# Moving the low part of a token-major tile from GpSimd to VectorE, with a reworked prefix loop around it

## The chip, the cores and the metric

One Trainium2 chip, all 8 of its cores, each running the same program on its own data. The time is the device time of the slowest core in microseconds; lower is better.

## What is computed

One layer of a hybrid encoder on a sequence of 4096 tokens with 1024 channels, float32. The part that the change touches is the gated linear attention group: keys `k` (4 heads of 64) and a decay `log_a` from a rank-16 projection, and a state that is carried from the start of the sequence.

```python
n = _rmsnorm(h, norm_w)
z = n @ w_in                                   # q, k, v, g, a_low and four conv parts
log_a = log_sigmoid(a_low @ w_alpha_up + b_alpha) / 16
# per chunk of 64 tokens: k_dec = k * exp(cum_end - cum), state = gamma * state + k_dec^T v
# each token reads the state at the end of its chunk: o = q^T state
o = _rmsnorm(o) * silu(g)
h = h + concat([o, conv part]) @ w_out
h = h + sigmoid(h @ w_ple_gate + b) * (p @ w_ple)
out = _rmsnorm(h)
```

## The kernel before

Each core owns 512 tokens (OWN) and needs the attention state that all tokens before it leave. It gets that state from a prefix of 3584 rows (PRE; rows before the sequence are zero) in reverse order, in 14 passes (NPRE) of 256 tokens (a pair of 128-token tiles, t = 0 and 1). A pass p does this:

- `keys`: the x pair, channel-major (XT), times the 272 columns of k and a_low, in three products of high and low parts (`three`: hi x hi, hi x lo, lo x hi), so that float32 precision is kept. The raw x is split by VectorE (`xt_high`, `xt_low`) into XTH and XTL.
- `keys_out` (ScalarE): k to `k_sb`, the 16 columns of a_low three times to `a_rep`, both times 1/rms (`rstd`).
- `turn_a` (TensorE transposes), `a_high` (ScalarE), `a_low` (VectorE): a_low transposed, split into aT.
- `logits` (TensorE), `logit_parts` (VectorE: z_min = min(z, 0), loga = 2 z_min - z, which is -|z|), `log_sigmoid` (ScalarE: Exp, then Ln(1 + .)), `scans` (VectorE, the cumulative sum of log_sigmoid), `decay` (ScalarE Exp to decT), `turn_decay` (TensorE), `decayed_keys` (VectorE: k times the decay, times rstd, to KD), `split_keys` (KDH, KDL).
- `outer`: the token-major x pair (high part XH by ScalarE in `x_high`; low part XL: `x_low`, t = 0 on VectorE and t = 1 on GpSimd) times the decayed keys, added up over all passes in four PSUM banks, M. `x_square` and `x_norm` on ScalarE make rstd.

Every engine runs its own list in the order written, so a waiting instruction holds all behind it. TensorE's order in pass p is: outer(p-1, 0) first half, turn_a(p), outer(p-1, 0) second half, logits(p), outer(p-1, 1), keys(p+1, 0), turn_decay(p), keys(p+1, 1). ScalarE's is: keys_out(p, 1), a_high(p), n_high and w_high where the pass has them, x_square(p+1, 0), log_sigmoid(p), x_square(p+1, 1), decay(p), x_norm(p+1), x_high(p+1, 0), keys_out(p+1, 0), x_high(p+1, 1). Beside the passes some work for the own rows runs: `own_squares` (GpSimd, passes 1 to 3), `w_high` and `w_low` of the first five weight tiles (passes 2 to 6, ScalarE and GpSimd, tiles WH and WL), `normalise` (VectorE, tile xo, passes 4 to 11), `n_high` and `n_low` (ScalarE and GpSimd, NH and NL, passes 5 to 12).

After the passes come the own 512 tokens as two further units, 14 and 15, through the same functions: keys(14, .), `turn_m` (M transposed, ScalarE makes MTH and VectorE MTL), turn_a(14), values(0), logits(14), values(1) and so on. Then the gates, the convolution, the output product and the per-layer gate, all weight products on TensorE. `psum_uses` gives each PSUM result a bank and a place in that bank's order; `fill` waits until the result before it in the bank was read. k and aT of tile t share bank 4 + t, z is in bank 6, the turned decay (`dec`) and `v0` are in bank 7. SyncE issues the loads; load_xt waits for the keys of three passes before and load_x for its outer products.

## Time and profile before

| | us |
|---|---|
| median of 3 runs (lowest to highest) | 538.0 (537.31 to 563.13) |
| profiled execution, span of the slowest core | 535.3 |
| profiled execution, spans of all 8 cores | 526.2 to 535.3 |
| end of the prefix passes in it (the last logits) | 233.2 |

The span is from a core's first instruction to its last; the profile gives no other time for that execution, and what lies around the span is read from the runs: the median is 2.7 us above it. Two runs lie within 0.7 us; the third, 563.13, is a disturbed one.

### The profile page before, as it was taken

To read this page: it belongs to the slowest core of one execution; us is meant where nothing else is said; L and a number is where in the kernel's file an instruction comes from. 1 tells how busy PE (TensorE), PEld (TensorE's weight loads), DVE (VectorE), ACT (ScalarE), POOL (GpSimd) and SP (SyncE) were. 2 spreads that over 40 slices of the span, in tenths; PEclk is the share of its full clock that TensorE was granted. 3 is DMA by queue.
4 is the path that set the end of the run, shared out by engine and by line. 5 is a ranking of instruction groups with operands and counts; after the bars stand their busy time and mean duration, and the time that the engine had idled before them with its cause. 6 is when DMAs were issued, how large, how long until landed. Compare 5 with 4: busy or idle time off the path is not lost. (4 is left out here: it accounts for less than half of the span.)

```text
span 535.3 us, 7139 instructions; the slowest of 8 cores (526.2 to 535.3 us)
## 1 busy us (share of the span) xinstructions
PE 478.4 (89%) x2760; PEld 417.0 (78%) x2760; DVE 294.0 (55%) x438; ACT 249.1 (47%) x439; POOL 215.9 (40%) x117
## 2 busy tenths in 40 slices
PE   4687769688899888899999999998999999999992
PEld 4586668577788877788989879897989888888891
DVE  3788998889898887644340520438632111105645
ACT  2573444565665664637411322187731322345463
POOL 2236893253422222325410044138564476635302
PEclk7789977899999998999999999999999999999996
DMA  7994314043444442062000122821232322323004
GB/s 191 328 318 180 150 72 197 12 189 155 158 157 158 158 158 79 2 240 80 1 0 1 40 78 80 279 86 70 85 112 80 100 98 78 119 78 101 18 1 157
DMA packets 15281, 62.12 MB, mean 116 GB/s; under 512 B 1584, under 2 KB 3856, under 8 KB 11664
## 3 DMA queue, kind: packets, MB, share of 16 engines
q1 hardware_dynamic: 15248, 61.67, 32.9%
q8 instruction: 22, 0.36, 0.3%
q14 instruction: 11, 0.09, 0.0%
HBM read 59.57 MB, written 2.10 MB: 115 GB/s over the span
## 5 line engine op out<-in xcount | busy, mean ns | idle before, releaser
L423 POOL TENSOR_TENSOR WL<-w_raw,WH 128x1024 fp32r<-128x1024 f32 x40 | 96.9, 2427 | 113.4 <-ACT WH L815 113.3
L423 POOL TENSOR_TENSOR XL<-x_raw,XH 128x1024 fp32r<-128x1024 f32 x14 | 39.3, 2808 | 104.9 <-ACT XH L815 104.9
L514 PE MATMUL bank<-NH,WH 128*128 128x512 f32 (+2 forms) x240 | 81.1, 338 | 0.6 <-issue 0.6
L516 PE MATMUL bank<-NH,WL 128*128 128x512 f32 (+2 forms) x240 | 80.4, 335 | 0.0
L515 PE MATMUL bank<-NL,WH 128*128 128x512 f32 (+2 forms) x240 | 80.2, 334 | 0.0
L514 PE MATMUL bank<-KAH,XTH 128*128 128x272 f32 x224 | 69.1, 308 | 9.1 <-POOL XTL L423 6.6
L516 PE MATMUL bank<-KAH,XTL 128*128 128x272 f32 x224 | 67.4, 301 | 0.0
L515 PE MATMUL bank<-KAL,XTH 128*128 128x272 f32 x224 | 67.4, 301 | 0.0
L815 ACT ACTIVATE WH<-w_raw 128x1024 fp32r<-128x1024 f32 x40 | 41.9, 1055 | 28.0 <-DMA w_raw<-w_tiles_dram 27.9
L514 PEld LDWEIGHTS bank<-KAH,XTH 128*128 128x128 f32 x224 | 45.4, 203 | 10.0 <-issue 9.4
L514 PEld LDWEIGHTS bank<-NH,WH 128*128 128x128 f32 x240 | 45.2, 188 | 5.9 <-issue 1.1
L516 PEld LDWEIGHTS bank<-NH,WL 128*128 128x128 f32 x240 | 45.3, 189 | 4.9
L515 PEld LDWEIGHTS bank<-NL,WH 128*128 128x128 f32 x240 | 45.4, 189 | 4.8
L514 PE MATMUL bank<-XH,KDH 128*128 128x512 f32 x112 | 47.6, 425 | 0.1
L515 PE MATMUL bank<-XL,KDH 128*128 128x512 f32 x112 | 46.2, 413 | 0.0
L516 PE MATMUL bank<-XH,KDL 128*128 128x512 f32 x112 | 46.0, 411 | 0.0
L515 PEld LDWEIGHTS bank<-KAL,XTH 128*128 128x128 f32 x224 | 45.3, 202 | 0.5
L516 PEld LDWEIGHTS bank<-KAH,XTL 128*128 128x128 f32 x224 | 45.0, 201 | 0.0
L1110 DVE TENSOR_TENSOR XTL<-xt_raw,XTH 128x1024 fp32r<-128x1024 f32 (+1 forms) x27 | 37.3, 1386 | 0.1
L876 ACT ACTIVATE loga<-loga 128x512 f32<-128x512 f32 x16 | 10.1, 633 | 48.8 <-DVE loga L1113 48.8
L828 ACT ACTIVATE squares<-x_raw 128x1024 bf16<-128x1024 f32 x28 | 29.2, 1043 | 2.5 <-issue 1.5
L571 PE MATMUL bank<-aT,wup 96*128 96x256 f32 x32 | 7.9, 330 | 25.2 <-DVE aT L1110 25.1
(176 smaller groups left out, 1073.9 us busy)
## 6 DMA issues: line engine op xcount, KB each, us to landing
w_raw<-w_tiles_dram SPq DMA_DIRECT2D x40, 512.0 KB, 3.5
x_raw<-x_pre_dram SPq DMA_DIRECT2D x13, 1024.0 KB, 4.9
xt_raw<-xt_pre_dram SPq DMA_DIRECT2D x12, 1024.0 KB, 7.3
xo<-x_own_dram SPq DMA_DIRECT2D x1, 2056.0 KB, 19.0
wv_raw<-w_v_dram SPq DMA_DIRECT2D x1, 2048.0 KB, 11.0
res<-x_own_dram SPq DMA_DIRECT2D x1, 2048.0 KB, 11.6
ka_raw<-w_ka_dram SPq DMA_DIRECT2D x4, 272.0 KB, 6.8
ka_raw<-w_ka_dram SPq DMA_DIRECT2D x1, 1088.0 KB, 6.4
```

The costliest lines, as they stand in the source:

```text
L423: pool.tensor_tensor(out_ap, raw_ap, hi_ap.bitcast(F32), ALU.subtract).then_inc(done, 1)
L514: nc.tensor.matmul(out_ap, hi, rhs_hi, start=start, stop=False)
L515: nc.tensor.matmul(out_ap, hi, rhs_lo, start=False, stop=False)
L516: return nc.tensor.matmul(out_ap, lo, rhs_hi, start=False, stop=stop)
L571: mm = nc.tensor.matmul(bank[:, f * PAIR:f * PAIR + PAIR], wup[:, f * P:f * P + P], aT[:], start=True, stop=True)
L815: return nc.scalar.activation(out_ap, in_ap, ACT.Copy, **kw)
L828: nc.scalar.activation(squares[:], x_raw[p % 3][:, t], ACT.Square, accum_out=ssq[:, t:t + 1]).then_inc(x_sq, 1)
L876: nc.scalar.activation(loga[:], loga[:], ACT.Exp).then_inc(z_exp, 1)
L1110: return nc.vector.tensor_tensor(out_ap, a, b, op)
```

## The change

Five things, all in the prefix passes and in the two own units that share their functions:

1. The low part XL of t = 1 is made by VectorE, not GpSimd. In passes 2 to 12 x_low(p+1, 0) stands between the scans and decayed_keys(p), and x_low(p+1, 1) behind the split and xt_low; xt_low(p+2, 0), which stood behind the scans, stands behind the split.
2. Both tiles' aT are turned into one use of bank 7 (before: bank 4 + t), copied and subtracted by one instruction each; turn_a waits for `a_made`, and a_rep is copied ahead of k_sb.
3. ScalarE makes |z| with Abs straight from PSUM, and Exp takes it with scale -1. VectorE's loga is gone; z_min waits for Abs.
4. rstd is applied to a_rep once and to k_sb squared (`rvar`, one more small Exp), so KD is one product of 128x512 in place of two with a scalar.
5. split_keys is one cast and one subtract over both tiles.

```diff
@@ -97,7 +97,7 @@
     for c in range(NCHAIN):
         if c == NPRE:
             order += [("q0", 4), ("q1", 5)]
-        order += [(f"k{c}{t}", 4 + t) for t in range(2)] + [(f"aT{c}{t}", 4 + t) for t in range(2)]
+        order += [(f"k{c}{t}", 4 + t) for t in range(2)] + [(f"aT{c}", 7)]
         order += [(f"z{c}", 6)]
         if c == STAT_PERIOD:
             order += [("xstat0", 6), ("xstat1", 7)]
@@ -258,11 +259,11 @@
 
         first_hi, first_lo_even, first_lo_odd = sem("first_hi"), sem("first_lo_even"), sem("first_lo_odd")
         xt_hi, xt_lo, second_lo = sem("xt_hi"), sem("xt_lo"), sem("second_lo")
-        x_hi, x_lo, x_lo1 = sem("x_hi"), sem("x_lo"), sem("x_lo1")
-        x_sq, x_ln, x_rstd, m_used, aT_hi = (sem(n) for n in ("x_sq", "x_ln", "x_rstd", "m_used", "aT_hi"))
-        z_cut, z_exp, z_ln = (sem(n) for n in ("z_cut", "z_exp", "z_ln"))
+        x_hi, x_lo = sem("x_hi"), sem("x_lo")
+        x_sq, x_ln, x_rstd, x_rvar, m_used = (sem(n) for n in ("x_sq", "x_ln", "x_rstd", "x_rvar", "m_used"))
+        a_made, aT_hi, z_abs, z_exp, z_ln = (sem(n) for n in ("a_made", "aT_hi", "z_abs", "z_exp", "z_ln"))
         scanned, cum_rest, decayed, gamma_made = (sem(n) for n in ("scanned", "cum_rest", "decayed", "gamma_made"))
-        kdec, kdec_hi, kdec_lo = sem("kdec"), sem("kdec_hi"), sem("kdec_lo")
+        kdec_hi, kdec_lo = sem("kdec_hi"), sem("kdec_lo")
 
         own_step, own_hi, own_lo, own_rstd = sem("own_step"), sem("own_hi"), sem("own_lo"), sem("own_rstd")
         n_made, n_hi, n_lo = sem("n_made"), sem("n_hi"), sem("n_lo")
@@ -439,11 +440,6 @@
                 pool.wait_ge(h_hi, m + 1)
                 low_part(HL[:, m], res[:, m], HH[:, m], h_lo)
 
-            def x_low(p):
-
-                pool.wait_ge(x_hi, 2 * p + 2)
-                low_part(XL[p % 3][:, 1], x_raw[p % 3][:, 1], XH[p % 2][:, 1], x_lo1)
-
             def own_squares(ks):
 
                 pool.wait_ge(own_loaded, 16)
@@ -463,7 +459,6 @@
                 low_part(XTL[0][:, k], xt_raw[0][:, k], XTH[0][:, k], first_lo_even)
             pool.wait_ge(xt_hi, 2)
             low_part(XTL[1][:, 4:KT], xt_raw[1][:, 4:KT], XTH[1][:, 4:KT], second_lo)
-            x_low(0)
             for p in range(NPRE):
                 if 0 < p <= STAT_PERIOD - 1:
                     own_squares(range((p - 1) * 3, min(KT, p * 3)))
@@ -471,8 +466,6 @@
                     w_low(p - RING_PERIOD)
                 if 0 <= p - NORM_PERIOD - 1 < KT:
                     n_low(p - NORM_PERIOD - 1)
-                if p + 1 < NPRE:
-                    x_low(p + 1)
             for i in range(4):
                 pool.wait_ge(wv_hi, i + 1)
                 low_part(WVL[:, 2 * i:2 * i + 2], wv_raw[:, 2 * i:2 * i + 2], WVH[:, 2 * i:2 * i + 2], wv_lo)
@@ -553,20 +546,19 @@
                 if c == 0:
                     pe.wait_ge(eye_loaded, 16)
                     pe.wait_ge(memsets, 6)
+                name = f"aT{c}"
+                bank = fill(name)
+                pe.wait_ge(a_made, 2 * c + 2)
                 for t in range(2):
-                    name = f"aT{c}{t}"
-                    bank = fill(name)
-
-                    wait_read(pe, f"k{c}{t}")
-                    done(nc.tensor.transpose(bank[0:UP, KA:KA + P], a_rep[:, t], ident[:]), name)
+                    mm = nc.tensor.transpose(bank[0:UP, t * P:t * P + P], a_rep[:, t], ident[:])
+                done(mm, name)
 
             def logits(c):
                 name = f"z{c}"
                 bank = fill(name)
                 if c == 0:
                     pe.wait_ge(up_lo, 1)
-                for t in range(2):
-                    wait_read(pe, f"aT{c}{t}")
+                wait_read(pe, f"aT{c}")
                 for f in range(2):
                     mm = nc.tensor.matmul(bank[:, f * PAIR:f * PAIR + PAIR], wup[:, f * P:f * P + P], aT[:],
                                           start=True, stop=True)
@@ -584,8 +576,8 @@
 
             def outer(p, t, fs):
 
-                pe.wait_ge(kdec_lo, 2 * p + t + 1)
-                pe.wait_ge((x_lo, x_lo1)[t], p + 1)
+                pe.wait_ge(kdec_lo, p + 1)
+                pe.wait_ge(x_lo, 2 * p + t + 1)
                 first, last = p == 0 and t == 0, p == NPRE - 1 and t == 1
                 for f in fs:
                     rows = slice(f * P, f * P + P)
@@ -831,10 +823,11 @@
                 act.wait_ge(x_sq, 2 * p + 2)
                 if p >= 2:
 
-                    wait_decayed_keys(act, p - 2)
-                nc.scalar.activation(rstd[p % 2][:], ssq[:], ACT.Ln, bias=eps[:], scale=1.0 / D_MODEL).then_inc(x_ln, 1)
+                    wait_read(act, f"k{p - 2}1")
+                nc.scalar.activation(rvar[p % 2][:], ssq[:], ACT.Ln, bias=eps[:], scale=1.0 / D_MODEL).then_inc(x_ln, 1)
                 act.wait_ge(x_ln, p + 1)
-                nc.scalar.activation(rstd[p % 2][:], rstd[p % 2][:], ACT.Exp, scale=-0.5).then_inc(x_rstd, 1)
+                nc.scalar.activation(rstd[p % 2][:], rvar[p % 2][:], ACT.Exp, scale=-0.5).then_inc(x_rstd, 1)
+                nc.scalar.activation(rvar[p % 2][:], rvar[p % 2][:], ACT.Exp, scale=-1.0).then_inc(x_rvar, 1)
 
             def x_high(p, t):
                 if p >= 2:
@@ -845,35 +838,39 @@
             def keys_out(c, t):
                 name = f"k{c}{t}"
                 bank = wait_filled(act, name)
-                if c > 0:
-
-                    wait_decayed_keys(act, c - 1)
                 if is_own(c):
-                    by = {}
+                    once, twice = {}, {}
                 else:
                     act.wait_ge(x_rstd, c + 1)
-                    by = {"scale": rstd[c % 2][:, t:t + 1]}
-                copy(k_sb[:, t], bank[:, 0:QK], **by)
+                    act.wait_ge(x_rvar, c + 1)
+                    once, twice = {"scale": rstd[c % 2][:, t:t + 1]}, {"scale": rvar[c % 2][:, t:t + 1]}
                 if c == 0 and t == 0:
                     act.wait_ge(memsets, 6)
                 if c > 0:
 
-                    wait_filled(act, f"aT{c - 1}{t}")
-                mm = copy(a_rep[:, t].rearrange("p (i r) -> p i r", r=32)[:, :, 0:RANK],
-                          bank[:, QK:KA].unsqueeze(1).broadcast_to([P, 3, RANK]), **by)
-                last_read(mm, name)
+                    wait_filled(act, f"aT{c - 1}")
+                copy(a_rep[:, t].rearrange("p (i r) -> p i r", r=32)[:, :, 0:RANK],
+                     bank[:, QK:KA].unsqueeze(1).broadcast_to([P, 3, RANK]), **once).then_inc(a_made, 1)
+                if c > 0:
+
+                    wait_decayed_keys(act, c - 1)
+                last_read(copy(k_sb[:, t], bank[:, 0:QK], **twice), name)
 
             def a_high(c):
                 if c > 0:
 
                     wait_filled(act, f"z{c - 1}")
-                for t in range(2):
-                    bank = wait_filled(act, f"aT{c}{t}")
-                    copy(aT[:, t * P:t * P + P], bank[0:UP, KA:KA + P]).then_inc(aT_hi, 1)
+                bank = wait_filled(act, f"aT{c}")
+                copy(aT[:], bank[0:UP, 0:PAIR]).then_inc(aT_hi, 1)
 
             def log_sigmoid(c):
-                wait_read(act, f"z{c}")
-                nc.scalar.activation(loga[:], loga[:], ACT.Exp).then_inc(z_exp, 1)
+                bank = wait_filled(act, f"z{c}")
+                if c > 0:
+
+                    act.wait_ge(scanned, (3 * c if c <= NPRE else 3 * NPRE + 2 * CPP * (c - NPRE)))
+                nc.scalar.activation(loga[:], bank[:].rearrange("p (f t) -> p f t", f=2), ACT.Abs).then_inc(z_abs, 1)
+                act.wait_ge(z_abs, c + 1)
+                nc.scalar.activation(loga[:], loga[:], ACT.Exp, scale=-1.0).then_inc(z_exp, 1)
                 act.wait_ge(z_exp, c + 1)
                 nc.scalar.activation(loga[:], loga[:], ACT.Ln, bias=1.0).then_inc(z_ln, 1)
 
@@ -1141,18 +1138,16 @@
                 k = slice(4 * half, 4 * half + 4)
                 tt(XTL[p % 3][:, k], xt_raw[p % 3][:, k], XTH[p % 2][:, k].bitcast(F32), ALU.subtract).then_inc(xt_lo, 1)
 
-            def x_low(p):
-
-                dve.wait_ge(x_hi, 2 * p + 1)
-                tt(XL[p % 3][:, 0], x_raw[p % 3][:, 0], XH[p % 2][:, 0].bitcast(F32), ALU.subtract).then_inc(x_lo, 1)
+            def x_low(p, t):
+
+                dve.wait_ge(x_hi, 2 * p + t + 1)
+                tt(XL[p % 3][:, t], x_raw[p % 3][:, t], XH[p % 2][:, t].bitcast(F32), ALU.subtract).then_inc(x_lo, 1)
 
             def a_low(c):
-                for t in range(2):
-                    dve.wait_ge(aT_hi, 2 * c + t + 1)
-                    cols = slice(t * P, t * P + P)
-                    name = f"aT{c}{t}"
-                    mm = tt(aT[64:UP, cols], ps[4 + t][64:UP, KA:KA + P], aT[64:UP, cols].bitcast(F32), ALU.subtract)
-                    last_read(mm, name)
+                dve.wait_ge(aT_hi, c + 1)
+                name = f"aT{c}"
+                mm = tt(aT[64:UP], ps[USES[name][0]][64:UP, 0:PAIR], aT[64:UP].bitcast(F32), ALU.subtract)
+                last_read(mm, name)
 
             def logit_parts(c):
 
@@ -1162,15 +1157,14 @@
                 if c > 0:
 
                     dve.wait_ge(decayed, c)
-                nc.vector.tensor_scalar(z_min[:], z, 0.0, 1.0, ALU.min, ALU.mult).then_inc(z_cut, 1)
-                dve.wait_ge(z_cut, c + 1)
-                mm = stt(loga[:], z_min[:], 2.0, z, ALU.mult, ALU.subtract)
-                last_read(mm, name)
+                dve.wait_ge(z_abs, c + 1)
+                last_read(nc.vector.tensor_scalar(z_min[:], z, 0.0, 1.0, ALU.min, ALU.mult), name)
 
             def scans(p):
 
 
                 dve.wait_ge(z_ln, p + 1)
+                wait_read(dve, f"z{p}")
                 here, before = cum[p % 2], cum[(p - 1) % 2]
                 if p >= 2:
                     dve.wait_ge(decayed, p - 1)
@@ -1187,6 +1181,7 @@
             def chunk_scans(c):
 
                 dve.wait_ge(z_ln, c + 1)
+                wait_read(dve, f"z{c}")
                 g = c - NPRE
                 dve.wait_ge(decayed, c - 1)
                 here = cum[c % 2]
@@ -1212,24 +1207,14 @@
                 if is_own(c):
 
                     wait_outer(dve, NPRE - 1)
-                    mm = tt(KD[c % 2][:], k_sb[:], bank[:].rearrange("p (t k) -> p t k", t=2), ALU.mult)
-                else:
-                    for t in range(2):
-                        mm = stt(KD[c % 2][:, t], k_sb[:, t], rstd[c % 2][:, t:t + 1], bank[:, t * QK:t * QK + QK],
-                                 ALU.mult, ALU.mult)
-                        if t == 0:
-                            mm.then_inc(kdec, 1)
+                mm = tt(KD[c % 2][:], k_sb[:], bank[:].rearrange("p (t k) -> p t k", t=2), ALU.mult)
                 last_read(mm, name)
 
             def split_keys(p):
-                dve.wait_ge(kdec, p + 1)
-                for t in range(2):
-                    if t == 1:
-                        wait_decayed_keys(dve, p)
-                    nc.vector.tensor_copy(KDH[p % 2][:, t], KD[p % 2][:, t]).then_inc(kdec_hi, 1)
-                for t in range(2):
-                    dve.wait_ge(kdec_hi, 2 * p + t + 1)
-                    tt(KDL[p % 2][:, t], KD[p % 2][:, t], KDH[p % 2][:, t].bitcast(F32), ALU.subtract).then_inc(kdec_lo, 1)
+                wait_decayed_keys(dve, p)
+                nc.vector.tensor_copy(KDH[p % 2][:], KD[p % 2][:]).then_inc(kdec_hi, 1)
+                dve.wait_ge(kdec_hi, p + 1)
+                tt(KDL[p % 2][:], KD[p % 2][:], KDH[p % 2][:].bitcast(F32), ALU.subtract).then_inc(kdec_lo, 1)
 
             def normalise(k):
                 dve.wait_ge(own_rstd, 1)
@@ -1343,29 +1328,32 @@
                     xt_low(1, 0)
                 logit_parts(p)
                 if p < 3:
-                    x_low(p)
+                    x_low(p, 0)
                 if 1 < p < NPRE - 2:
                     xt_high(p + 2, 0)
                     xt_high(p + 2, 1)
                 scans(p)
-                if 1 < p < NPRE - 2:
-                    xt_low(p + 2, 0)
+                if p < 3:
+                    x_low(p, 1)
+                if 1 < p < NPRE - 1:
+
+                    x_low(p + 1, 0)
                 decayed_keys(p)
                 split_keys(p)
                 if p < 2:
 
                     xt_high(p + 2, 0)
                     xt_high(p + 2, 1)
+                if p + 2 < NPRE:
                     xt_low(p + 2, 0)
-                if p + 2 < NPRE:
                     xt_low(p + 2, 1)
+                if 1 < p < NPRE - 1:
+
+                    x_low(p + 1, 1)
                 if p == STAT_PERIOD - 1:
                     split_own_sum()
                 if 0 <= p - NORM_PERIOD < KT:
                     normalise(p - NORM_PERIOD)
-                if 1 < p < NPRE - 1:
-
-                    x_low(p + 1)
             dve.wait_ge(ka_hi, KT + 1)
             tt(KAL[:], ka_raw[:], KAH[:].bitcast(F32), ALU.subtract).then_inc(ka_lo, 1)
             for half in range(2):
```

## Rows read from the trace of the kernel before

**Rows 1.** The page, part 1: busy time, share, instructions of each engine
```profile
PE 478.4 (89%) x2760; PEld 417.0 (78%) x2760; DVE 294.0 (55%) x438; ACT 249.1 (47%) x439; POOL 215.9 (40%) x117
```

**Rows 2.** Timeline of PE: logits of passes 0, 4, 7, 12, 13 (start, us, instruction)
```profile
24.15 0.48 PE L571 MATMUL bank<-aT,wup 96*128 96x256 f32 x2 [1.95 <-DVE aT L1110]
...
99.65 0.67 PE L571 MATMUL bank<-aT,wup 96*128 96x256 f32 x2 [4.18 <-DVE aT L1110]
...
146.73 0.48 PE L571 MATMUL bank<-aT,wup 96*128 96x256 f32 x2 [1.72 <-DVE aT L1110]
...
220.59 0.48 PE L571 MATMUL bank<-aT,wup 96*128 96x256 f32 x2 [1.73 <-DVE aT L1110]
...
233.18 0.40 PE L571 MATMUL bank<-aT,wup 96*128 96x256 f32 x2
```

**Rows 3.** Timeline of DVE, pass 8 to the logits of pass 9
```profile
160.54 0.49 DVE L1110 TENSOR_TENSOR aT<-bank,aT 32x128 fp32r<-32x128 f32 x2
161.69 0.69 DVE L1165 TENSOR_SCALAR z_min<-bank 128x512 f32<-128x512 f32 x1 [0.66 <-PE bank L571]
162.42 0.69 DVE L1113 SCALAR_TENSOR_TENSOR loga<-z_min,bank 128x512 f32<-128x512 f32 x1
163.03 1.29 DVE L1127 CAST XTH<-xt_raw 128x1024 fp32r<-128x1024 f32 x2
...
164.55 1.39 DVE L1184 TENSOR_TENSOR_SCAN cum<-z_min,cum,loga 128x256 f32<-128x256 f32 x2
165.85 1.20 DVE L1110 TENSOR_TENSOR XTL<-xt_raw,XTH 128x1024 fp32r<-128x1024 f32 x1
167.94 0.87 DVE L1113 SCALAR_TENSOR_TENSOR KD<-k_sb,rstd,bank 128x256 f32<-128x256 f32 x2 [0.88 <-PE bank L582]
...
169.80 1.22 DVE L1110 TENSOR_TENSOR XTL<-xt_raw,XTH 128x1024 fp32r<-128x1024 f32 x1
170.94 2.89 DVE L1113 SCALAR_TENSOR_TENSOR xo<-xo,vec,own_r 128x514 f32<-128x514 f32 x1
173.75 1.21 DVE L1110 TENSOR_TENSOR XL<-x_raw,XH 128x1024 fp32r<-128x1024 f32 x1
...
176.15 0.69 DVE L1165 TENSOR_SCALAR z_min<-bank 128x512 f32<-128x512 f32 x1 [0.66 <-PE bank L571]
```

**Rows 4.** Timeline of POOL: low parts in passes 6 and 8
```profile
131.18 2.40 POOL L423 TENSOR_TENSOR WL<-w_raw,WH 128x1024 fp32r<-128x1024 f32 x1 [2.25 <-ACT WH L815]
...
170.59 2.69 POOL L423 TENSOR_TENSOR XL<-x_raw,XH 128x1024 fp32r<-128x1024 f32 x1 [8.94 <-ACT XH L815]
```

**Rows 5.** Timeline of ACT: WH of pass 6, then pass 8 and 9
```profile
130.06 1.04 ACT L815 ACTIVATE WH<-w_raw 128x1024 fp32r<-128x1024 f32 x1
...
166.03 0.63 ACT L893 ACTIVATE decT<-cum 128x512 f32<-128x512 f32 x1 [0.55 <-DVE cum L1184]
...
166.99 1.04 ACT L815 ACTIVATE XH<-x_raw 128x1024 fp32r<-128x1024 f32 x1
...
173.87 0.63 ACT L815 ACTIVATE NH<-xo 128x514 fp32r<-128x514 f32 x1 [0.90 <-DVE xo L1113]
...
175.35 0.19 ACT L828 ACTIVATION_READ_ACCUMULATOR squares<-x_raw 128x1 f32 x1
```

**Rows 6.** Groups by shape: own-unit KD (min/median/max ns), then the prefix's table load
```profile
L1110 DVE TENSOR_TENSOR KD<-k_sb,bank x2: 677/683/689, 279.1 to 309.5; 128x512 f32<-128x512 f32 x2
...
L961 ACT ACT_TABLE_LOAD x1 | 1.3, 1283 | 0.7 <-PEq L1508 0.7
```

**Rows 7.** Timelines of PE, ACT and DVE around turn_a(14)
```profile
261.14 0.38 PE L561 MATMUL bank<-ident,a_rep 128*96 128x128 f32 x2
...
262.90 0.46 ACT L815 ACTIVATE aT<-bank 96x128 fp32r<-96x128 f32 x2
...
264.16 0.49 DVE L1110 TENSOR_TENSOR aT<-bank,aT 32x128 fp32r<-32x128 f32 x2
```

**Rows 8.** Windows: busy us of PE, PEld, DVE, ACT, POOL; PEclk; DMA
```profile
68.00:72.00 4.00, 3.76 (x17) 3.79 (x18) 4.00 (x5) 3.04 (x7) 3.67 (x2) 0.50 0.32 131
```

More of the change, by code:

```diff
@@ L219, in build @@
         rstd = [sb(f"rstd{i}", [P, 2]) for i in range(2)]
+        rvar = [sb(f"rvar{i}", [P, 2]) for i in range(2)]
         own_at = region("own_sums_region", 3 * 2080)
```

## Prediction

> **What bounds the kernel now.** I read the page first: TensorE is busy nine tenths of the span, VectorE a little over half [rows 1]. An average over unlike stages settles nothing, so the next view was TensorE's logits matmuls, one pair of them in each of the 14 passes of the prefix loop; the distance between two of them is the length of a pass [rows 2]. From pass 0 to 4 the passes take 24.15 to 99.65, 75.5 us; from 4 to 7 they take 47.1 us; from 7 to 12, 73.9 us (the one walked below is 14.46); the last takes 12.6 us. That last one has no idle time before its logits, while the steady ones have 1.7 us (released by "DVE aT"). So a pass of pure TensorE work is 12.6 us, and a steady pass is 1.85 us longer because VectorE hands aT over late.
>
> The third view, VectorE's own timeline of one such pass, shows why [rows 3]. The engine's instructions follow each other with hardly a hole: a wait of 0.66 us for the logits, 0.88 us for the turned decay, the rest is work. One row stands out: the normalise step xo takes 2.89 us for 514 columns, while z_min takes 0.69 us for 512. It starts at 170.94, GpSimd's XL (the low part of the second half of the x pair) runs from 170.59 to 173.28 [rows 4], and xo ends at 173.83, 0.55 us behind it. The two engines shut each other out here; xo's own work is about 0.6 us and 2.2 us of it are a wait for GpSimd's XL. Removing that XL attacks the right stall. What takes its place decides the case.
>
> **The change, for a steady pass.** I walk VectorE's chain from logits to logits. Before it is 161.69 to 176.15, 14.46 us [rows 3].
>
> 1. Removed stall: xo from 2.81 (start to start) to 0.6, so -2.2 us.
> 2. Added: the second x_low on VectorE, at the 1.14 us (start to start) that XTL at 169.80 takes, so +1.14. It stands behind the x_high that it needs (the copy XH of t = 1 is over long before), so it waits for nothing.
> 3. x_low(p+1, 0) now stands between the scans and decayed_keys, where XTL stood. XTL waited for nothing. The new one waits for XH of t = 0, which is queued on ScalarE behind decay and x_norm: scans end at 165.94, decT starts at 166.03, XH starts at 166.99 and ends at 168.03 [rows 5], and the extra Exp of x_norm puts about 0.1 in front of it. So XL starts 2.2 us behind the scans and decayed_keys 3.3 us behind them. Before, the XTL and the rest of the wait for the turned decay made 2.0 to 2.1 us of the same stretch (165.85 to 167.94). That is +1.2. The XTL itself moves behind the split and is counted by 2.
> 4. Logits to scans. Removed: z_min then loga on VectorE, then Exp and Ln. Now Abs on ScalarE comes first, and VectorE's z_min waits for it. Abs is priced by decT of the same 128x512, 0.63 [rows 5]. The sum of VectorE's part is unchanged if Abs can start at once: 0.70 for Abs in place of 0.72 for loga. It can't. ScalarE's queue has NH (needs xo) and the square of the next pair ahead of it: NH at 173.87, the reader of the square ends at 175.54, so 1.7 us after xo ended at 173.83 ScalarE is free. Before, this was hidden under z_min and loga. Now xo is VectorE's last instruction ahead of aT, so the logits are ready only 1.0 us behind xo's end, and Abs stands 0.7 us in ScalarE's queue. In total +0.7.
> 5. Merged instructions: two KD of this form become one of 128x512, 0.68 [rows 6]; the split saves one cast and one subtract start, and aT too. The hole between the casts' end at 164.32 and the scans at 164.55 shrinks too, as Ln is done earlier. Together between -0.1 and -0.4; I take -0.3.
>
> The sum is -2.2 + 1.14 + 1.2 + 0.7 - 0.3 = +0.5 us, a steady pass of 15.0. The merged split also makes TensorE wait about 0.9 us for KDL before the outer products; this is absorbed, since VectorE's chain is the longer one. Both big terms can be wrong by a wait of theirs, so I keep -1.0 to +1.2 per pass. Six such passes (7 to 13): +3.
>
> **Passes 4 to 7** have w_high and the weight tile's low part too. ScalarE's WH (1.04, less the 0.1 by which neighbours overlap) stands in front of Abs as well, and so lies on the path now: +0.95 more, 1.45 per pass. GpSimd's WL of 2.40 [rows 4] still locks VectorE's casts, as before. Three passes: +4.3; bounds 0 to +6 (before, part of that lock was swallowed by the wait for the decay, which has no slack left now).
>
> **Passes 0 to 4** hold GpSimd's squares of the own rows, WL and four of the XL. Each XL gone is up to 2.2 us less, each x_low on VectorE 1.2 us more, Abs 0.7 more, and the squares now come without a gap once their data is there, so they still lock most of VectorE's instructions. I take 0, between -4 and +4.
>
> **The end of the prefix.** This is the largest single new wait. All the aT turns go to bank 7, and v0 is in bank 7 too. values(0) on TensorE now must wait until a_low(14) has read aT. Before, the turns (261.14 to 261.52) were followed at once by values(0), whose work covered the rest. ScalarE copies aT at 262.90, behind the eight MTH copies, and VectorE reads it at 264.16, behind the eight MTL [rows 7]. With one copy and one subtract in place of two each the read is over at about 264.6, so TensorE stands from 261.5 to 264.7: +3.2 us, and everything behind this, values, weights, gates, output, is work of TensorE without a hole, so nothing gives it back. Bounds +2.8 to +3.6.
>
> And the clock. After the idle time that ended at 68.2 us TensorE ran at a granted clock of 0.50, its lower level of 1.2 GHz, through the window 68 to 72 [rows 8]: four microseconds at half rate lose 2 us. A hole of 3.2 us ahead of values(0) probably brings the same: +2, bounds 0 to +3. The Trainium skill, "TensorE: Matmul & The Clock Gate", Part 1, says that the clock falls to its lower level after idleness; the trace agrees in the row named. By that rule the sum is what I have; were the clock to hold, it would be 2 us lower.
>
> Other moves cost nothing I can find: a_rep ahead of k_sb lets the turns start 0.4 us earlier, but TensorE has outer products in front of them; rstd squared into k_sb costs the one extra 0.2 us Exp (counted in 3); the DMA issues keep their waits (keys filled, outer products done) and shift with them. A table load is the one unknown: Abs has no row before. A load takes 1.28 us [rows 6] and the whole prefix has a single one; two per pass would be up to 2.6 x 16 = 41 us. The Trainium skill, "ScalarE: Activation LUTs", Table sets, says that abs is a filler in every set; by it nothing is added. No row here shows an Abs.
>
> **The sum.** 0 + 4.3 + 3 + 3.2 + 2 = +12.5 us. The profiled core's span of 535.3 becomes 547.8; the median of the runs stands 2.7 above that span, so 538.0 becomes 550.5 us, +2.3%. A difference under 2% can't be told from none here (527.2 to 548.8 us).
>
> **The rivals.**
> (a) The new waits are partly swallowed: the clock doesn't fall, the early passes gain from the XL that are gone, and passes 4 to 7 cost a microsecond less each. Then 550.5 - 2 - 2 - 3 = 543.5, within 2%. For it: the first four passes are the longest, and GpSimd's XL is part of what makes them so. Against it: the steady passes have their waits from a chain that repeats, and the wait for bank 7 has no cover. 0.32.
> (b) Faster: VectorE's stall behind GpSimd was all that mattered. Then x_low(p+1, 0) finds XH ready and Abs finds ScalarE free, the steady chain is 15.0 - 2.2 - 0.7 = 12.1, and TensorE's 12.6 is the bound. Eight passes gain 1.85 to 3, three early ones 2 to 3, 24 us, less 5 at the end of the prefix: 519. It decides if XH of t = 0 is over less than 0.9 us behind the scans; by rows 5 it takes 2.1. 0.05.
> (c) The change does less than it says (the GpSimd lock moves from XL to WL, NL and the squares, which find VectorE busier), and the new waits stack: passes 4 to 7 at +2 each, early passes +4: 556. 0.12, counted with the forecast as slower.
> (d) Two table loads per pass for Abs, at 1.28 us each: 550.5 and up to 41, some 590. Against it: a load sits in the prefix once, and Exp, Ln, Copy and Square all run behind it. 0.02.
> The forecast itself, 549 to 554, has 0.49.
>
> **How the numbers follow.** Faster 0.05; within 2%: rival (a) and a little of the forecast's lower edge, 0.36; slower 0.59. The range must leave out no more than 2 in 10: from 541 (rival a with its bounds) to 557 (rival c).
>
> **What would show it.** In the changed kernel: xo at 0.6 us in a steady pass; a wait of VectorE's XL for ScalarE's XH of about 2.2 us; z_min waiting for Abs; steady passes of 15.0 us, passes 4 to 7 of about 17; one idle of TensorE of about 3.2 us ahead of values(0), its releaser VectorE's aT, and a granted clock of 0.5 behind it. Wrong would be steady passes of 12.6 (then b), any second table load in the prefix (d), or no idle ahead of values(0).

## The result and the profile after

The changed kernel takes 547.1 us (median of 4 runs, 545.8 to 548.2); the kernel before took 538.0 in the same comparison. The ratio is 1.017 (1.0146 to 1.0194): 9.1 us slower where 12.5 was forecast, inside the range, but on the near side of 2%, where the forecast held the far side likelier. Ratios here leave out runs in which one half of the chip was disturbed. The profiled execution took 545.8 us; its slowest core, core 1, spans 544.0. The mean span of the eight cores went from 531.9 to 541.3, +9.3.

The page of the changed kernel, part 1, as in [rows 1]:

```profile
PE 481.9 (89%) x2760; PEld 418.5 (77%) x2760; DVE 270.8 (50%) x378; ACT 256.9 (47%) x453; POOL 175.1 (32%) x103
```

VectorE and GpSimd are both less busy (294.0 and 215.9 before) and the kernel is slower. TensorE's logits, core 1, as in [rows 2] (start, duration, instruction, idle time ahead of it and its releaser):

```profile
22.45 0.48 PE L563 MATMUL bank<-aT,wup 96*128 96x256 f32 x2 [1.55 <-DVE aT L1107]
...
95.33 0.77 PE L563 MATMUL bank<-aT,wup 96*128 96x256 f32 x2 [3.77 <-DVE aT L1107]
...
145.75 0.47 PE L563 MATMUL bank<-aT,wup 96*128 96x256 f32 x2 [1.32 <-DVE aT L1107]
160.77 0.48 PE L563 MATMUL bank<-aT,wup 96*128 96x256 f32 x2 [1.34 <-DVE aT L1107]
...
220.84 0.47 PE L563 MATMUL bank<-aT,wup 96*128 96x256 f32 x2 [1.34 <-DVE aT L1107]
233.66 0.40 PE L563 MATMUL bank<-aT,wup 96*128 96x256 f32 x2
```

A steady pass takes 15.02 us (145.75 to 160.77, and five of them up to 220.84), where before had 14.46. The same marks on all eight cores, mean in us, say where the time came from ("13 to 14" holds the end of the prefix and the first work behind it; the hole is the time from the start of turn_a(14)'s two matmuls, which take 0.38 us together, to the start of values(0)):

| stretch | before | after | difference | forecast |
|---|---|---|---|---|
| up to the logits of pass 0 | 22.8 | 22.9 | +0.1 | 0 |
| passes 0 to 4 | 73.3 | 71.7 | -1.6 | 0 |
| passes 4 to 7 | 47.3 | 50.6 | +3.3 | +4.3 |
| passes 7 to 12 | 72.9 | 75.1 | +2.2 | +2.5 |
| pass 12 to 13 | 13.2 | 12.8 | -0.4 | +0.5 |
| logits 13 to 14 | 33.75 | 38.5 | +4.8 | +5.2 |
| of it, the hole | 0.14 | 3.50 | +3.4 | +3.2 |

That makes +8.4 of the +9.3; the other 0.9 us lies behind the last unit's logits, where the cores of the kernel before differ among themselves by 3.6 us, and wasn't followed. VectorE in pass 8, core 1, against [rows 3]:

```profile
160.20 0.42 DVE L1107 TENSOR_TENSOR aT<-bank,aT 32x256 fp32r<-32x256 f32 x1
162.49 0.69 DVE L1161 TENSOR_SCALAR z_min<-bank 128x512 f32<-128x512 f32 x1 [1.87 <-ACT loga L871]
163.22 1.29 DVE L1124 CAST XTH<-xt_raw 128x1024 fp32r<-128x1024 f32 x2
164.43 0.16 DVE L1173 COPY cum<-cum 128x2 f32<-128x2 f32 x1
164.50 1.39 DVE L1178 TENSOR_TENSOR_SCAN cum<-z_min,cum,loga 128x256 f32<-128x256 f32 x2
168.11 1.23 DVE L1107 TENSOR_TENSOR XL<-x_raw,XH 128x1024 fp32r<-128x1024 f32 x1 [2.23 <-ACT XH L807]
169.25 0.68 DVE L1107 TENSOR_TENSOR KD<-k_sb,bank 128x512 f32<-128x512 f32 x1
...
171.03 2.35 DVE L1107 TENSOR_TENSOR XTL<-xt_raw,XTH 128x1024 fp32r<-128x1024 f32 x2
173.30 1.22 DVE L1107 TENSOR_TENSOR XL<-x_raw,XH 128x1024 fp32r<-128x1024 f32 x1
174.44 0.75 DVE L1110 SCALAR_TENSOR_TENSOR xo<-xo,vec,own_r 128x514 f32<-128x514 f32 x1
175.22 0.42 DVE L1107 TENSOR_TENSOR aT<-bank,aT 32x256 fp32r<-32x256 f32 x1
177.51 0.69 DVE L1161 TENSOR_SCALAR z_min<-bank 128x512 f32<-128x512 f32 x1 [1.87 <-ACT loga L871]
```

The stall in xo is gone (2.89 to 0.75). A new wait stands between the scans and KD, 2.23 us of XL for ScalarE's XH, where KD alone waited 0.88 before; and z_min, which waited 0.66 us for the logits, now waits 1.87 for Abs. ScalarE in the same pass, against [rows 5]:

```profile
165.98 0.63 ACT L890 ACTIVATE decT<-cum 128x512 f32<-128x512 f32 x1 [1.25 <-DVE cum L1178]
...
167.03 1.04 ACT L807 ACTIVATE XH<-x_raw 128x1024 fp32r<-128x1024 f32 x1
...
175.22 0.63 ACT L807 ACTIVATE NH<-xo 128x514 fp32r<-128x514 f32 x1 [1.70 <-DVE xo L1110]
...
176.71 0.19 ACT L820 ACTIVATION_READ_ACCUMULATOR squares<-x_raw 128x1 f32 x1
176.80 0.58 ACT L871 ACTIVATE loga<-bank 128x512 f32<-128x512 f32 x1
```

XH is queued behind decT, and Abs (0.58 us) behind NH and the square of the next pair, whose reader ends at 176.9. The end of the prefix on TensorE, against [rows 7]:

```profile
261.62 0.38 PE L553 MATMUL bank<-ident,a_rep 128*96 128x128 f32 x2
...
265.12 0.50 PE L507 MATMUL bank<-WVH,NH 128*128 128x512 f32 x1 [3.12 <-DVE aT L1107]
```

Behind it the granted clock fell, as in [rows 8] (window; busy us of PE, PEld, DVE, ACT, POOL; PEclk; DMA share and GB/s):

```profile
267.00:269.00 2.00, 2.00 (x6) 1.61 (x5) 0.00 (x0) 0.00 (x0) 2.00 (x2) 0.50 0.00 0
```

In three of the eight cores nothing was lost (logits 13 to 14 in 37.1 us, which is the hole alone); in the others it was 38.7 to 39.9. The idle time was the same 3.12 us in all eight.

### The profile page after: what moved, and what is told of

Its sections match the earlier page's. It is cut to its first block and busy times, and to the rows that moved or that the text cites. A ratio compares the mean times of both kernels' runs of the same rounds, so it can differ in the third digit from the quotient of the medians.

```text
span 544.0 us, 7119 instructions; the slowest of 8 cores (537.9 to 544.0 us)
## 1 busy us (share of the span) xinstructions
PE 481.9 (89%) x2760; PEld 418.5 (77%) x2760; DVE 270.8 (50%) x378; ACT 256.9 (47%) x453; POOL 175.1 (32%) x103
## 5 line engine op out<-in xcount | busy, mean ns | idle before, releaser
L1107 DVE TENSOR_TENSOR XL<-x_raw,XH 128x1024 fp32r<-128x1024 f32 x28 | 35.7, 1276 | 26.8 <-ACT XH L807 26.7
L424 POOL TENSOR_TENSOR NL<-xo,NH 128x514 fp32r<-128x514 f32 x8 | 11.4, 1419 | 80.6 <-ACT NH L807 80.6
L1107 DVE TENSOR_TENSOR XTL<-xt_raw,XTH 128x1024 fp32r<-128x1024 f32 (+1 forms) x27 | 34.6, 1317 | 0.1
L507 PEld LDWEIGHTS bank<-XH,KDH 128*128 128x128 f32 x112 | 21.9, 195 | 11.7 <-DVE KDL L1107 8.3
## 6 DMA issues: line engine op xcount, KB each, us to landing
w_raw<-w_tiles_dram SPq DMA_DIRECT2D x40, 512.0 KB, 3.6
```

The costliest lines, as they stand in the source:

```text
L424: pool.tensor_tensor(out_ap, raw_ap, hi_ap.bitcast(F32), ALU.subtract).then_inc(done, 1)
L507: nc.tensor.matmul(out_ap, hi, rhs_hi, start=start, stop=False)
L1107: return nc.vector.tensor_tensor(out_ap, a, b, op)
```

## Experiments

The waits that the change brought were taken away one by one, and the move of XL and the rest (the rework, items 2 to 5 of the change and the new places on VectorE) were each taken alone. The single items of the rework were not. Stretches are those of the table above. A figure for a stretch is the mean of the cores whose granted clock was 0.95 or more on the average of the span; where it isn't, this is said.

### The last turn in another bank

```
-        order += ... + [(f"aT{c}", 7)]
+        order += ... + [(f"aT{c}", 4 if c == NPRE else 7)]
```

> The changed kernel, with aT of the first own unit (14) in bank 4 in place of bank 7; all else stays. Theory (the aT turn and v0 in one bank make TensorE stand): the 3.4 us between turn_a(14) and values(0) falls to 0.14, and the stretch at the lower clock behind it (1.4 us on average over the cores) goes too, so 4.8 us less than the changed kernel: 547.1 becomes 542.3, and nothing before pass 13 moves. Rival (the hole is paid anyway, since ScalarE and VectorE are late for the logits of unit 14): the idle time moves to the logits of unit 14, and the time stays at 546 to 547.

Measured: 540.9 us, ratio 1.0068 (1.0026 to 1.0109). TensorE of core 1 at the same place:

```profile
262.94 0.38 PE L553 MATMUL bank<-ident,a_rep 128*96 128x128 f32 x2
263.08 0.48 PE L507 MATMUL bank<-WVH,NH 128*128 128x512 f32 x1
```

The hole is gone (0.14 from start to start), logits 13 to 14 take 33.7 again, and on the mean of all eight cores the passes stay at 50.7 and 75.1 (four of them had a mean clock of 0.915 to 0.920). The wait for bank 7 with the clock behind it is worth 4.8 us on the mean core, and the ratio falls from 1.017 to 1.007.

### VectorE's order of before put back

```
                 scans(p)
-                if 1 < p < NPRE - 1:
-                    x_low(p + 1, 0)
+                if 1 < p < NPRE - 2:
+                    xt_low(p + 2, 0)
                 decayed_keys(p)
                 split_keys(p)
+                if 1 < p < NPRE - 1:
+                    x_low(p + 1, 0)
```

> The changed kernel, with VectorE's xt_low(p+2, 0) back between the scans and decayed_keys in passes 2 to 11, and x_low(p+1, 0) behind the split in passes 2 to 12. Theory (x_low waits for ScalarE's XH ahead of decayed_keys): KD starts 2.1 us behind the scans and not 3.3, a steady pass falls from 15.0 to 13.8, ten passes at 1.2 each: 547.1 becomes 535. Rival (the passes are held by ScalarE's queue, with Abs in it, and VectorE's place for XL doesn't matter): passes stay at 15.0, the wait moves to another instruction, and the time stays at 545 to 547.

Measured: 533.2 us, ratio 0.9927 (0.9898 to 0.9956): faster than both kernels. On the two cores with a clock of 0.966 a steady pass takes 13.31 us, passes 4 to 7 take 44.3 and passes 0 to 4 68.5; the other six had 0.907 to 0.922 and steady passes of 14.14. The hole stays 3.5. VectorE of core 0:

```profile
155.56 0.69 DVE L1107 TENSOR_TENSOR KD<-k_sb,bank 128x512 f32<-128x512 f32 x1 [0.53 <-PE bank L574]
...
157.35 1.22 DVE L1107 TENSOR_TENSOR XL<-x_raw,XH 128x1024 fp32r<-128x1024 f32 x1
```

XL stands behind the split now and waits for nothing. The order was worth 1.7 us of every steady pass; the theory had 1.2.

### ScalarE: Abs ahead of everything late

```
+                if 0 < p < NPRE - 1:
+                    x_square(p + 1, 0)
+                log_sigmoid(p)
                 if 0 <= p - NORM_PERIOD - 1 < KT:
                     n_high(...)
                 ...
                     w_high(p - RING_PERIOD)
-                if 0 < p < NPRE - 1:
-                    x_square(p + 1, 0)
-                log_sigmoid(p)
```

> The changed kernel, with ScalarE's n_high and w_high moved behind log_sigmoid (the square of the next pair stays ahead of it). Theory (Abs stands behind NH, WH and the square): the square runs before the logits are ready, Abs starts at once; passes 7 to 12 fall by 0.7 to 14.3 each, the three passes with WH by 1.0 to 1.7; 3.6 + 4 in sum: 547.1 becomes 539.5. Rival (Abs isn't what VectorE is late for, since the casts and the scans behind it would then wait for another thing): passes stay within 0.2 of 15.0 and the time at 546.

Measured: 549.5 us, ratio 1.0233 (1.0201 to 1.0265), 0.6% slower than the changed kernel: a miss. A steady pass is 15.64. VectorE of core 0, then GpSimd of the same core:

```profile
176.31 0.69 DVE L1161 TENSOR_SCALAR z_min<-bank 128x512 f32<-128x512 f32 x1 [1.39 <-ACT loga L871]
...
178.24 1.27 DVE L1173 COPY cum<-cum 128x2 f32<-128x2 f32 x1
```

```profile
178.10 1.38 POOL L424 TENSOR_TENSOR NL<-xo,NH 128x514 fp32r<-128x514 f32 x1 [14.26 <-ACT NH L807]
```

The wait for Abs fell by 0.48 (0.7 was expected). But NH is later, so GpSimd's NL starts later, and the copy of two columns, 0.16 us in the changed kernel, takes 1.27 and ends with NL: +1.11. The two make +0.63, and the pass grew by 0.62. Passes 5 and 6, which have WH, fell by 1.4 each as expected; pass 4 grew by 1.6, which wasn't followed.

### ScalarE: only the square ahead

The same edit with n_high and w_high left where they were, so that NL doesn't move.

> The changed kernel, with only the square of the next pair moved, ahead of n_high and w_high on ScalarE: it fills the idle time in front of NH, and NH, WH stay ahead of log_sigmoid, so GpSimd's NL and WL start where they did. Theory (Abs late by 0.5 us, by 1.5 in a pass with WH; the loss of the kernel with NH behind Ln came from NL, which then met VectorE's copy of the sums): steady passes fall by 0.5 to 14.5, passes 4 to 7 by 1.0 each, VectorE's copy of the sums stays at 0.2 us: 547.1 becomes 541.5. Rival (anything that makes Abs earlier is lost again at the next wait): passes stay at 15.0 and the time at 547.

Measured: 543.8 us, ratio 1.0079 (1.0051 to 1.0106). VectorE of core 0:

```profile
174.39 0.69 DVE L1161 TENSOR_SCALAR z_min<-bank 128x512 f32<-128x512 f32 x1 [1.39 <-ACT loga L871]
```

The steady pass is 14.54, as expected: 0.48 of the 1.87 was the square's place. NH's place is worth nothing: z_min waits the same 1.39 with NH ahead of Abs here and behind it in the experiment above. What is left is mostly the wait for the logits (0.66 in [rows 3]) and Abs itself (0.58). Passes 4 to 7 fell by 0.6 in all where 1.0 each was expected. In pass 6 of core 0 the wait for Abs did fall by 1.04, from 2.82 to 1.78:

```profile
128.67 0.69 DVE L1161 TENSOR_SCALAR z_min<-bank 128x512 f32<-128x512 f32 x1 [1.78 <-ACT loga L871]
129.39 3.40 DVE L1124 CAST XTH<-xt_raw 128x1024 fp32r<-128x1024 f32 x2
```

But the two casts behind it, 2.40 us in the changed kernel, take 3.40, as they start that much earlier under GpSimd's WL: the microsecond went from the wait into the lock, and the rival held in these passes.

### The move alone

The kernel before, with x_low(p, 1) on VectorE and nothing of the rework (loga, order, splits and banks as they were):

```
                 scans(p)
+                if p < 3:
+                    x_low(p, 1)
...
-                    x_low(p + 1)
+                    x_low(p + 1, 0)
+                    x_low(p + 1, 1)
```

> The kernel before, with one edit: the low part of t = 1 is made by VectorE, right behind that of t = 0 at the end of a pass (in passes 0 to 2 behind the scans), and by GpSimd no more. No other part of the rework. Theory (the move in itself pays; the waits of the rework ate it): xo falls from 2.8 to 0.7, XL adds 1.14; a steady pass goes from 14.45 to 13.4, nine passes gain about 1 us each, the early ones 0 to 1: 538.0 becomes 529, between 526 and 532. Rival (VectorE is the busy engine of the prefix, and 14 more instructions of 1.2 us on it are the cost of the change): passes grow by 1.1 us, 538.0 becomes 550.

Measured: 531.8 us, ratio 0.9893 (0.9835 to 0.995). VectorE of core 0:

```profile
143.82 0.75 DVE L1105 SCALAR_TENSOR_TENSOR xo<-xo,vec,own_r 128x514 f32<-128x514 f32 x1
144.49 2.36 DVE L1102 TENSOR_TENSOR XL<-x_raw,XH 128x1024 fp32r<-128x1024 f32 x2
```

The pass is 13.46, passes 4 to 7 are 42.5 and passes 0 to 4 68.2. VectorE's second XL costs 1.14 and the freed xo gives 2.1: the move alone is a gain. (Six cores ended at 513 to 520 us in the profiled execution, two at a clock of 0.91 at 527 and 529; the last section comes back to that.)

### The rework alone

The changed kernel, with the low part of the second half back on GpSimd (x_lo1 and the pool function of before put back). The rework here holds the new place of x_low(p+1, 0) too.

> The changed kernel, with one part undone: the low part of t = 1 is made by GpSimd again, as in the kernel before (outer waits for it as it did there); all the rework stays. Theory (the rework costs, and the move took a part of that back): VectorE loses the 1.14 us of one XL and gets back 2.1 us of standing behind GpSimd's XL, so a steady pass goes from 15.0 to 16.0 and the time from 547 to 556. Rival (the move is what made the change slow): a steady pass falls to 13.9 and the time to 537.

Measured: 561.8 us, ratio 1.0435 (1.0393 to 1.0476); the steady pass is 16.09 as expected, the total is 5.8 above. The stretches are means of all eight cores, whose clock was 0.933 to 0.956. VectorE, then GpSimd of core 0:

```profile
164.44 4.56 DVE L1115 TENSOR_TENSOR XTL<-xt_raw,XTH 128x1024 fp32r<-128x1024 f32 x2
168.92 0.74 DVE L1118 SCALAR_TENSOR_TENSOR xo<-xo,vec,own_r 128x514 f32<-128x514 f32 x1
```

```profile
164.86 3.06 POOL L424 TENSOR_TENSOR XL<-x_raw,XH 128x1024 fp32r<-128x1024 f32 x1 [9.25 <-ACT XH L815]
```

GpSimd's XL now meets the two XTL (4.56 in place of 2.35) and not xo. The lock follows whatever VectorE has at that time. The four corners, in us (the kernel's time is the median of its own runs):

| | passes 0 to 4 | 4 to 7 | a steady pass | kernel |
|---|---|---|---|---|
| before | 73.3 | 47.3 | 14.46 | 538.0 |
| move alone | 68.2 | 42.5 | 13.46 | 531.8 |
| rework alone | 77.6 | 53.8 | 16.09 | 561.8 |
| both (the change) | 71.7 | 50.6 | 15.02 | 547.1 |

The move is worth 1.0 to 1.07 us per steady pass and 5 to 6 in passes 0 to 4, with or without the rework; the rework costs 1.6 per steady pass either way. The order experiment says of what: with VectorE's order of before, the rest of the rework has steady passes of 13.31 beside the move's 13.46, and passes 4 to 7 of 44.3 beside 42.5. So VectorE's order is all of the 1.6; what the rest of the rework costs is 1.8 us in passes 4 to 7, and the hole.

### The remedies together

Bank and order of the first two experiments in one kernel:

> The changed kernel with two of its placements mended together: aT of unit 14 in bank 4, and x_low(p+1, 0) behind the split with xt_low(p+2, 0) ahead of decayed_keys. Theory (the two waits lie in different stretches and add up): 5.5 and 13 us less, 547.1 becomes 528.5. Rival (with shorter passes the first unit's wait was hidden behind later work): it is no faster than the kernel with the order alone, 533.

Measured: 528.2 us (522.9 to 535.1), ratio 0.975 (0.9689 to 0.9811); a steady pass of 13.31, no hole. The two add up. With the square ahead too:

> All three placements mended: bank 4, the VectorE order, and ScalarE's square ahead of NH and WH. Theory: steady passes of 12.8, close to the 12.6 of TensorE's own work, passes 4 to 7 of 13.8; 5.5 us less than the kernel with the first two, so 523 to 525, faster than the kernel before by 2.5% and than before with the move alone. Rival (TensorE's clock and its own order hold the pass at 13.3 once VectorE is no longer late): 528, no different from the kernel with two.

Measured: 529.3 us, ratio 0.9724 (0.9664 to 0.9784). The pass is 13.31 again and not 12.8: the theory missed and the rival's number held, though not for the rival's reason, as the next experiment shows. VectorE of core 0:

```profile
157.77 0.69 DVE L1107 TENSOR_TENSOR KD<-k_sb,bank 128x512 f32<-128x512 f32 x1 [1.01 <-PE bank L574]
...
165.56 0.69 DVE L1161 TENSOR_SCALAR z_min<-bank 128x512 f32<-128x512 f32 x1 [1.39 <-ACT loga L871]
```

The half microsecond taken from z_min's wait (1.87 to 1.39) stands at KD (0.53 to 1.01), which waits for TensorE's turned decay (the means of the cores at full clock are 518.8 us in the kernel with two remedies and 519.8 here). So work had to be put into that wait:

```
                     xt_low(p + 2, 0)
+                    xt_low(p + 2, 1)
                 decayed_keys(p)
```

> The kernel with all three placements mended, and VectorE's xt_low(p+2, 1) moved ahead of decayed_keys too, next to xt_low(p+2, 0). In that kernel a steady pass stayed at 13.3 and VectorE stood 1.0 us before KD for the turned decay, which TensorE makes only behind keys(p+1, 0). Theory (the pass is now the fixed way from logits to turned decay on TensorE plus what VectorE has queued between KD and aT): 1.14 us leaves that queue and goes into the idle time, a steady pass falls to TensorE's own 12.6, five passes save 0.7 each and the three passes 4 to 7 about as much: cores at full clock end 5 us earlier, 519 to 521 becomes 514 to 516. Since the time is that of the slowest core, and pairs of cores with a mean clock of 0.91 ended 8 us later in the kernels with short passes, the time falls from 529 to 520 to 527. Rival (TensorE is the bound already at 13.3, through its clock): passes stay at 13.3.

Measured: 522.3 us, ratio 0.9624 (0.9551 to 0.9697). TensorE's logits of core 3, without idle time ahead of them:

```profile
152.65 0.41 PE L563 MATMUL bank<-aT,wup 96*128 96x256 f32 x2
165.15 0.40 PE L563 MATMUL bank<-aT,wup 96*128 96x256 f32 x2
```

The steady pass is 12.5 us, TensorE's own work, and KD has no wait. Passes 4 to 7 went the other way, from 44.3 to 46.9, so the cores end at 515 to 521 us, 1.7 earlier on the mean than those at full clock ahead of this step, and not at the 514 to 516 that were expected. The rest of the 7 us between the two medians comes with the runs that had a pair of cores at a lower clock, three of five there and two of six here. Passes 5 and 6 of core 3:

```profile
109.75 3.41 DVE L1124 CAST XTH<-xt_raw 128x1024 fp32r<-128x1024 f32 x2
...
122.67 0.42 DVE L1107 TENSOR_TENSOR aT<-bank,aT 32x256 fp32r<-32x256 f32 x1 [1.17 <-ACT aT L807]
125.76 0.69 DVE L1161 TENSOR_SCALAR z_min<-bank 128x512 f32<-128x512 f32 x1 [2.67 <-ACT loga L871]
```

In the kernel without this step the casts take the same 3.41, under GpSimd's WL and NL, but aT waits for nothing and z_min for 1.79. So what grew is the wait for ScalarE's aT and for Abs behind it. The likely cause is that with more work ahead of decayed_keys KDL, the outer products and the turn behind them come later; it wasn't tried by itself.

The same step on the move alone (the kernel before with the moved low part and xt_low(p + 2, 1) ahead of decayed_keys):

> The kernel before with the low part of t = 1 on VectorE, and xt_low(p+2, 1) ahead of decayed_keys. It tells what the rework is worth once both are placed well. Theory (both kernels then reach TensorE's 12.6 in a steady pass, and Abs, merged KD and one aT turn gave only slack): 13.46 becomes 12.6, cores at full clock end at 514 to 516 as in the other kernel, the time within 1% of it. Rival (the rework's shorter VectorE list is still needed, as VectorE's idle time before KD was 0.9 here and not 1.1): passes of 13.0 and a time 2 to 4 us above the other kernel.

Measured: ratio 0.9512 (0.9415 to 0.9609) in the two of eight runs in which all cores had full clock, 514.7 and 516.3 us. The median of all eight is 529.3, 1.3% above the other kernel where 1% was expected, since in the other six runs one to three pairs of cores were granted less clock and ended last. The profiled one:

```profile
core 0: 512.0 us, clock 0.967
...
core 7: 527.3 us, clock 0.915
```

On the cores at full clock the steady pass is 12.53, and passes 4 to 7 take 41.7. This kernel and the one ahead of it beat both the kernel before and the changed one. The move with the two xt_low well placed gives all of it; the rework adds nothing on top (its passes 4 to 7 are 5.2 longer).

## Why the prediction was right or wrong

The direction, the places of the new waits and their releasers came out; the outcome that was held likeliest, more than 2% slower, didn't. The sum was 3.4 us too high, because four of its five terms were sized too high. All five together were 4.2 us too high on the mean core; 0.9 of that came back behind the last unit's logits, where the sum had nothing, and so much of the nearness is luck.

**The steady pass** was forecast at 15.0 and is 15.02. In the same cuts as in the prediction: scans' end to KD took 2.00 us and takes 3.36, +1.36 (forecast +1.2, XL behind XH; the order experiment gives it back and 0.35 more, as KD waits 0.53 us there and 0.88 in the kernel before). From the first XTL behind the split to aT 5.20 became 4.19, -1.01 (forecast -2.2 + 1.14 = -1.06; xo came out at 0.75, not 0.6). From aT to the scans' end 5.40 became 5.69, +0.29 (forecast +0.7 for Abs behind NH and the square, less 0.3 for the merges). KD and the split gave back 0.08. In ScalarE's queue the square costs 0.48, by the experiment that moved it, and NH nothing.

**Passes 7 to 13** gave +1.8 on the mean core and not +3, though the term was right for a core at full clock. On a core without a fall of the clock the five passes took 72.3 us before and take 75.1, and the last took 12.6 and takes 12.8: +3.0. But in the kernel before six of the eight cores had one pass among the six that took 1.5 us more, at the lower clock, and in the changed kernel none has one; that is the missing 1.2. Core 0 over these passes, first before and then after, with the granted clock behind the busy times:

```profile
147.00:233.00 86.00, 77.40 (x480) 68.81 (x479) 69.83 (x109) 50.33 (x105) 23.94 (x12) 0.98 0.30 112
147.00:233.00 86.00, 76.05 (x474) 66.80 (x473) 59.69 (x84) 51.56 (x110) 6.49 (x5) 1.00 0.33 123
```

The 0.98 is one stretch of some 3 us (0.51 in the window 207 to 209). Why the slower passes of the changed kernel have none was not tried.

**Passes 4 to 7**: +3.3, not +4.3. The term took three like passes at +1.45. Passes 5 and 6 gave more, +1.9 and +1.6; pass 4 gave -0.3. In it ScalarE makes the root of the own rows (own_r) ahead of XH, and TensorE began it at the lower clock, in seven cores before (16.4 to 17.7 us; the eighth, at full clock, took 14.95) and in all eight after (16.0 to 17.0). Before, KD waited there for the turned decay; after, XL waits for XH (core 7 of each):

```profile
106.35 0.87 DVE L1113 SCALAR_TENSOR_TENSOR KD<-k_sb,rstd,bank 128x256 f32<-128x256 f32 x2 [3.54 <-PE bank L582]
```

```profile
103.53 1.23 DVE L1107 TENSOR_TENSOR XL<-x_raw,XH 128x1024 fp32r<-128x1024 f32 x1 [4.03 <-ACT XH L807]
```

So the way from the scans' start to KD grew by 0.5 us there and not by 1.4, and z_min waits 1.68 and not 2.82, as WH is over long before. In passes 5 and 6 that way grew by 1.8 and 1.6, as KD had waited only 0.4 and 0.7 there, and WH's 0.95 in front of Abs is there in full: z_min waits 2.82 where it waits 1.87 in pass 8. Pass 6 of core 1, VectorE and then GpSimd:

```profile
131.36 0.69 DVE L1161 TENSOR_SCALAR z_min<-bank 128x512 f32<-128x512 f32 x1 [2.82 <-ACT loga L871]
132.08 2.40 DVE L1124 CAST XTH<-xt_raw 128x1024 fp32r<-128x1024 f32 x2
```

```profile
129.78 2.40 POOL L424 TENSOR_TENSOR WL<-w_raw,WH 128x1024 fp32r<-128x1024 f32 x1 [12.93 <-ACT WH L807]
```

VectorE now waits while WL runs, and its casts start only when WL is almost over. They took 2.70 before (core 0):

```profile
133.14 2.70 DVE L1127 CAST XTH<-xt_raw 128x1024 fp32r<-128x1024 f32 x2
```

That wait and lock trade against each other is shown by the experiment with the square alone, where 1.04 less of the one was 1.00 more of the other. z_min, which reads PSUM alone, ran its usual 0.69 us in the middle of WL. The Trainium skill, "SBUF — State Buffer", Who interferes with whom, says that a VectorE instruction with two SBUF inputs and a GpSimd instruction that reads SBUF shut each other out, and that one with at most one SBUF input outside the two-port modes is free of it. The trace agrees for both: z_min at 0.69 here, and xo at 2.89 in [rows 3].

**Passes 0 to 4**: -1.6, not 0. The zero was two large terms taken as equal. The runs size them: the move gives -5.1 to -5.9 and the rework costs +3.5 to +4.3. Of the latter 3.2 is VectorE's order, by the experiment that put it back; the forecast's list for these passes doesn't name XL's wait for XH, though passes 2 and 3 have it.

**The end of the prefix**: 3.4 against 3.2, with the releaser that was named, and 0 in the kernel that changed only the bank.

**The clock**: +1.4 against +2. It fell to 0.50 on core 1, but three of eight cores lost nothing, and the term took the loss for certain.

**Table loads**: none was added; the prefix has the same single load of 1.28 us, ahead of its 14 Abs. Rival (d) is out. Rival (b) is out for this kernel (15.02, not 12.6); its reasoning, that TensorE's 12.6 is the bound once both waits are away, is what the last two experiments reached. Rival (a), partly swallowed waits at 543.5, named three of the four sizes that were too high (early passes, passes 4 to 7, clock) and took them too far; the time lies midway between it and the forecast. Rival (c)'s idea that the lock moves to other work holds in the two experiments on ScalarE's order and in the rework alone, not in the steady pass of the changed kernel.

**Expectations that missed**: Abs ahead of everything (549.5 for an expected 539.5, through NL and the copy), the weight passes in the run with the square alone, the shorter pass with all three remedies, the weight passes with xt_low moved (+2.6 where -2 was expected), the early passes of the rework alone, passes 4 to 7 of the move alone (-4.8 where about -3 was expected), and the last two kernels' times within 1% of each other. In the first and the third one wait was taken away and the next one on VectorE's chain wasn't priced.

## What to carry to other kernels

When an in-order engine sets the pass, write down for every instruction when its input is ready and put the ones whose input comes late behind those whose input is there: the same instructions in another order were worth 1.7 us per pass here, more than the move itself (1.0). Taking a shut-out between two engines away paid with and without the rework here; what lost was that other edits put VectorE's instructions behind a third engine's queue. And check who reads the PSUM bank of the last iteration, where no next pass covers the wait. Test the parts of a change alone: here one was a gain of 1%, the other a loss of 4%, and together they looked like a small loss.

## What the runs showed of the hardware

A VectorE copy of 2 columns took 0.16 us, and 1.27 where it started 0.14 us behind a GpSimd subtraction over SBUF, with which it ended: the wait was set by the other instruction and not by the size of the blocked one.

The same idle time of TensorE, 3.12 us on all eight cores, was followed by the lower clock on five (0.50 in a window of 2 us on core 1) and by full clock on three. In the kernel before the clock also fell behind an idle time of 1.73 us (core 0, ahead of the logits at 204.57; 0.64 in the window 205 to 207 and 0.51 in the next).

Pairs of neighbouring cores show a mean granted clock of 0.91 to 0.92 beside 0.96 to 0.97 for the others, in some executions of ten of the twelve kernels here. In the bank experiment such cores ended with the others (534.7 to 538.3 beside 535.7 to 541.0 us), since a pass of such a core takes 14.14 us by itself (the order experiment) and the pass here was 15.02. With steady passes of 12.5 to 13.5 us they end 4 to 16 us behind the others on the mean (core 7 of the last kernel at 527.3, core 0 at 512.0), and the slowest core gives a good part of the gain back. What lowers the clock of a pair wasn't found.
